# The S5 opening of a two-block transformer kernel: four projection blocks before the scan, and the gated product in halves

### What is the reference?

```python
def s5_mixer(x, w_in, lam_re, lam_im, log_dt, b_re, b_im, c_re, c_im, d_skip, w_glu, b_glu, w_out):
    u, z = jnp.split(x @ w_in, 2, axis=-1)              # 2048 -> 1024 + 1024
    dt = jnp.exp(log_dt)[:, None]
    mag = jnp.exp(lr * dt); ar = mag * jnp.cos(li * dt); ai = mag * jnp.sin(li * dt)
    ...                                                 # bbar from ar, ai, b_re, b_im
    bu_r = jnp.einsum('lbgc,gpc->lbgp', ug, bbar_r); bu_i = ...
    _, _, h_r, h_i = lax.associative_scan(..., axis=0)  # over the 256 positions
    y = C_re h_r - C_im h_i + d_skip * u
    g = jax.nn.gelu(y)
    y = g * jax.nn.sigmoid(g @ w_glu + b_glu)
    return (y * jax.nn.silu(z)) @ w_out

def memory_cross_attention(h, m, w_q, w_kv, w_o, q_g, k_g):   # m = rms_norm(mem, g)
    kv = (m @ w_kv).reshape(b, nm, 2, N_X_HEADS, X_HEAD_DIM)
    ...
```

### What was edited?

Eight things are done together:

- loads: the blocks of x and the first two weight blocks alternate; 17 rows of constants are loaded from ScalarE's queue; the loads of B, C and the position table go from the start of GpSimd's program to behind the landing of x;
- the turned constants go to a bank of the second accumulator pair, right after the turn of x, and are copied as soon as possible; the numbers that only later layers need are computed after the gate (`later_numbers`) and after `kv[1]` (`last_numbers`);
- the scan begins after four blocks of u; the other four head the list of items, and four of the scan's half steps take two items;
- u is copied out of the accumulator by ScalarE and no longer by VectorE;
- the mean squares of the memory rows are made by ScalarE (Square with a sum along the row), and ScalarE scales all of these rows, where VectorE did the statistics and half of the rows;
- the last memory block stands ahead of the last `s5_outputs`;
- the gate's products take the first half of the gelu (four tiles) for two chunks, and then the second half; the gelu's low part moves in the arena;
- the gated tiles are split into high and low in two pieces, the first already after the third chunk.

```diff
-        S5_FILL = [1] * 29 + [0, 1, 0]
+        S5_FILL = [1, 1, 1, 2, 1, 1, 1, 2, 1, 1, 1, 2, 1, 1, 1, 2] + [1] * 13 + [0, 1, 0]
+        U_FIRST = 4
...
             at = s5_u
-            fetch(at.src(0, 0, 0), at.kt, at.block(0, 0) % SLOTS, 0, 0)
             for k in range(2):
                 cols = slice(k * D // 2, (k + 1) * D // 2)
                 sp.dma_start(xtok[:, :, cols], a["x"][0, :, cols].rearrange("(m p) d -> p m d", p=P))\
                     .then_inc(x_landed[k], 16)
-            for dst, src in rows:
+                fetch(at.src(0, 0, k), at.kt, k, k, k)
+            for dst, src in rows[ACT_ROWS:]:
                 sp.dma_start(dst, src).then_inc(consts_landed, 16)
-            for n in range(1, SLOTS):
+            for n in range(2, SLOTS):
                 fetch(at.src(0, n // 2, n % 2), at.kt, n, n, n)
...
+            pool.wait_ge(x_landed[1], 16)
+            for k, name in enumerate(("a_b_re", "a_b_im")):
+                pool.dma_start(b_raw[:, k, :].rearrange("p (j c) -> p j c", c=GROUP),
+                               a[name][0].rearrange("(j h) q c -> (h q) j c", h=2)).then_inc(b_landed, 16)
...
+            def glu_half(c, k):
+
+                ph = s5_glu
+                if k == 0 and ph.chunk0 + c >= 2:
+                    pe.wait_ge(drained[ph.pair(c)], ph.pair_uses(0, c))
+                banks = acc[:, 2 * ph.pair(c):2 * ph.pair(c) + 2, 0:T]
+                pe.wait_ge(l_made, 2 * ph.block(c, 0) + 1 + k)
+                pe.wait_ge(act_l, split_steps(S_GELU) + 1 + k)
+                s = ph.block(c, 0) % SPLIT_SLOTS
+                high, low = (w[:, s, :].rearrange("p (t n) -> p t n", t=ph.kt) for w in (wH, wL))
+                half = ph.kt // 2
+                for f in range(ph.cols // P):
+                    for t in range(half * k, half * (k + 1)):
+                        for n, (x, w) in enumerate(((geluH, high), (geluL, high), (geluH, low))):
+                            ins = pe.matmul(banks[:, f, :], w[:, t, f * P:(f + 1) * P], x[:, t, :],
+                                            start=t == 0 and n == 0, stop=t == ph.kt - 1 and n == 2)
+                ins.then_inc((halves_done, blocks_done)[k], 1)
...
-            items = join(block_steps(s5_z), *(join(mem_turn(l), block_steps(kv_mem[l][0], TURN_MEM[l]),
+            items = join(u_blocks, block_steps(s5_z), *(join(mem_turn(l), block_steps(kv_mem[l][0], TURN_MEM[l]),
                                                    block_steps(kv_mem[l][1])) for l in range(DEPTH)))
-            pe.wait_ge(cols_copied, 3)
             s5_turn(0)
             next(items)
-            pe.wait_ge(lam_exp, 1)
             s5_inputs(0)
             alternate(s5_steps(), items, S5_FILL)
+            next(items)
             s5_outputs(HALVES - 1)
-            next(items)
-            pe.wait_ge(act_l, split_steps(S_GELU + 1))
-            dense(s5_glu)
+            for c in range(0, s5_glu.body, 2):
+                glu_half(c, 0)
+                glu_half(c + 1, 0)
+                glu_half(c, 1)
+                glu_half(c + 1, 1)
             dense(s5_out, splits=[S_GLU])
...
+                act.wait_ge(mem_landed, 16)
+                for m in range(MT):
+                    if m > 0:
+                        act.wait_ge(mem_squares, m)
+                    act.activation(zT5[:, :, :].rearrange("p a t -> p (a t)"), hs[:, m, :], ACT.Square,
+                                   accum_out=row_sums[:, m, 0:1]).then_inc(mem_squares, 1)
...
+                for _ in block_steps(s5_u, lambda i, c, src: act.activation(
+                        uT[:, bass.ds(i * 4 + 2 * c, 2), :], src, ACT.Identity)):
...
             next(items)
+            act.wait_ge(gelu_done, 1)
+            act.wait_ge(y_ready, HALVES - 1)
+            split_piece(S_GELU, 0)
             s5_gelu(1)
-            split(S_GELU, gelu_done)
+            act.wait_ge(gelu_done, 2)
+            split_piece(S_GELU, 1)
...
-            dense(s5_glu, glu_gate)
-            await_chunks(act, kv_mem[1][1])
-            split(S_GLU, glu_mixed)
+            for c, _ in enumerate(block_steps(s5_glu, glu_gate)):
+                if c == 2:
+                    await_chunks(act, kv_mem[1][1])
+                    act.wait_ge(glu_mixed, 1)
+                    split_piece(S_GLU, 0)
+            act.wait_ge(glu_mixed, 2)
+            split_piece(S_GLU, 1)
...
-                dve.wait_ge(mem_landed, 16)
-                row_stats(hs, 0)
...
-                row_stats(hs, 1)
-                chain.settle()
-                mean_of_squares(False)
+                yield
+                dve.wait_ge(mem_squares, 2)
+                dve.tensor_copy(mean_sq[:, :], row_sums[:, :, 0:1].rearrange("p m o -> p (m o)")).then_inc(ms_ready, 1)
                 yield
                 row_scale(RMS_MEM)
-                scale_rows(hs)
...
             next(items)
+            split_piece(S_GELU, 0)
             s5_sum(SSM_TILES - 1)
-            split(S_GELU)
+            split_piece(S_GELU, 1)
...
+                if c == 2:
+                    split_piece(S_GLU, 0)
+            split_piece(S_GLU, 1)
+            later_numbers()
             residual(s5_out, ALPHA)
```

More of the change, by code:

```diff
@@ L171, in program @@
             ffn_tmp = over.enter_context(nc.sbuf_tensor("ffn_tmp", [P, 3, 2, T], F32))
-            geluL = over.enter_context(nc.sbuf_tensor("geluL", [P, 8, T], F32R))
         geluH = hidL[:, 8:16, :]
@@ L180, in program @@
             outL = over.enter_context(nc.sbuf_tensor("outL", [P, FT, T], F32R))
+        with ExitStack() as over:
+            over.enter_context(nc.sbuf_tensor("below_gelu", [P, 10752], F32))
+            geluL = over.enter_context(nc.sbuf_tensor("geluL", [P, 8, T], F32R))
         xoH, xoL = hidH[:, 8:8 + XH, :], hidH[:, 12:12 + XH, :]
@@ L301, in program @@
         ldt_landed, b_landed, ln_landed = sem("ldt_landed"), sem("b_landed"), sem("ln_landed")
+        step_sizes, mem_squares = sem("s5_step_sizes"), sem("mem_squares_summed")
         pad_landed, pad_stored, bias_landed = sem("pad_landed"), sem("pad_stored"), sem("bias_landed")
@@ L590, in drain_chunk @@
             first = 2 * ph.pair(c)
-            src = acc[:, first, :].rearrange("p (f t) -> p f t", t=T) if ph.style == "feat" else \
+            src = acc[:, first:first + 2, 0:T] if ph is s5_glu else \
+                acc[:, first, :].rearrange("p (f t) -> p f t", t=T) if ph.style == "feat" else \
                 acc[:, first:first + 2, :]
@@ L639, in program @@
         assert len(rows) == N_CONST
+        ACT_ROWS = 17
         block = ctx.enter_context(nc.Block())
@@ L731, in _ @@
                                pattern=[[-1, P]], channel_multiplier=1).then_inc(ident_made, 1)
[L732 to L737, removed]
             for at in (GRID - 1, 3 * GRID - 1):
@@ L786, in _ @@
             pool.engine_nop().then_inc(masks_made, 1)
[L787 to L793, removed]
+            pool.wait_ge(x_landed[1], 16)
+            for k, name in enumerate(("a_b_re", "a_b_im")):
+                pool.dma_start(b_raw[:, k, :].rearrange("p (j c) -> p j c", c=GROUP),
+                               a[name][0].rearrange("(j h) q c -> (h q) j c", h=2)).then_inc(b_landed, 16)
+            for k, name in enumerate(("a_c_re", "a_c_im")):
+                pool.dma_start(c_raw[:, k, :].rearrange("p (f q) -> p f q", q=STATES),
+                               a[name][0].rearrange("(f g) c q -> (g c) f q", f=8)).then_inc(b_landed, 16)
+            pool.dma_start(rpb_pad[:, GRID - WIN_C:GRID - WIN_C + RPB_C],
+                           a["na_rpb_2"][0].rearrange("h r c -> (h r) c")).then_inc(pad_landed, 16)
             def widen(i):
@@ L825, in _ @@
             phase(0)
-            phase(1)
+            pool.wait_ge(b_landed, 64)
+            pool.tensor_scalar(c_raw[:, 1, :], c_raw[:, 1, :], -1.0, None, ALU.mult).then_inc(c_signed, 1)
+            pool.wait_ge(c_signed, 1)
             pool.wait_ge(bbar_ready, 1)
             widen(0)
+            phase(1)
             widen(1)
+            pool.wait_ge(pad_landed, 16)
+            pool.dma_start(rpb_dram, rpb_pad[:, :]).then_inc(pad_stored, 16)
             for q in range(2, HALVES):
@@ L1217, in _ @@
             turn(TURN_X, xtok)
-            blocks = block_steps(s5_u, TURN_X)
-            next(blocks)
             pe.wait_ge(consts_landed, 16 * N_CONST)
             pe.wait_ge(s5_dt, 1)
[L1222 to L1231, removed]
+            second = acc[:, 2 * s5_u.pair(1), :]
+            pe.transpose(second[:, 0:P], rowsA[:, :], ident[:, :])
+            pe.transpose(second[:, P:2 * P], rowsB[:, :], ident[:, :])
+            pe.transpose(second[:, 2 * P:3 * P], rowsC[:, :], ident[:, :]).then_inc(cols_turned, 1)
+            u_blocks = block_steps(s5_u, TURN_X)
+            next(u_blocks)
+            next(u_blocks)
+            pe.wait_ge(cols_copied, 3)
+            for _ in range(U_FIRST - 2):
+                next(u_blocks)
             def s5_turn(i):
@@ L1245, in s5_inputs @@
```

(96 more changed lines are left out.)

11 lines of the change are left out of this document (removed).

### What does the profiler show before the change?

How to read it: one execution, slowest core, us unless ns; L and a number is a source line. 1 busy time by engine, 2 the same in 40 slices (tenths; PEclk the granted TensorE clock), 3 DMA queues, 4 the chain that set the end, 5 groups by cost and what they waited for, 6 DMA issues and landing times.

```text
span 3674.7 us, 47996 instructions
## 1 busy us (share of the span) xinstructions
PE 3554.3 (97%) x20133; PEld 3069.1 (84%) x20133; DVE 2225.3 (61%) x2908; ACT 1682.6 (46%) x2272; POOL 234.4 (6%) x236
## 2 busy tenths in 40 slices
PE   7888999999999999999999999999999999999999
PEld 7767788999977887888888888888878888888887
DVE  6997644555657555666555555565656665555554
ACT  4444434655645433455444434444434544344343
POOL 3662000000000020000000000000000000000000
PEclk9999999999999999999999999999999999999999
DMA  8334566555555564446656666666424566666664
GB/s 219 99 100 159 155 187 169 149 155 151 143 194 155 180 171 138 149 149 183 193 190 189 184 195 183 190 177 184 132 97 138 147 187 192 194 185 185 193 185 148
DMA packets 859479, 613.12 MB, mean 167 GB/s; under 512 B 10402, under 2 KB 752401, under 8 KB 858240
## 3 DMA queue, kind: packets, MB, share of 16 engines
q1 hardware_dynamic: 857168, 602.24, 56.3%
q0 software_dynamic: 2096, 7.81, 0.8%
HBM read 607.85 MB, written 2.16 MB: 166 GB/s over the span
## 4 chain that ended last, share of the span: by engine, by line
PE 88%; DVE 6%; ACT 2%; POOL 2%; issue 1%; DMA 0%; SPq 0%; DVEq 0%; ACTq 0%
PE acc L996 29%; PE acc L1011 28%; PE acc L1013 14%; PE acc L1027 10%; PE psC L1209 2%; DVE wL L2186 1%; PE psA L1178 1%; PE psA L1154 1%; PE psB L1192 1%; DVE arena L2621 1%; POOL arena L815 1%; DMA xtok<-in_x 0%; PE psA L1313 0%; ACT wH L1538 0%; ACT arena L1510 0%
## 5 line engine op out<-in xcount | busy, mean ns | idle before, releaser
L2186 DVE TENSOR_TENSOR wL<-ring,wH 128x1024 fp32r<-128x1024 f32 x1128 | 1369.0, 1237 | 823.3 <-ACT wH L1538 818.1
L1538 ACT CAST wH<-ring 128x1024 fp32r<-128x1024 f32 x1128 | 1160.0, 1049 | 987.5 <-PE acc L1013 480.6
L1011 PE MATMUL acc<-act,wH 128*128 128x512 f32 x4480 | 1587.9, 399 | 3.1 <-DVE wL L2186 1.5
L1013 PE MATMUL acc<-act,wL 128*128 128x256 f32 x4480 | 1252.5, 280 | 0.0
L1011 PEld LDWEIGHTS acc<-act,wH 128*128 128x128 f32 x4480 | 841.7, 188 | 211.1 <-DVE act L2126 3.3
L1013 PEld LDWEIGHTS acc<-act,wL 128*128 128x128 f32 x4480 | 845.2, 189 | 2.7 <-issue 1.9
L1027 PE MATMUL acc<-act,wH 128*128 128x256 f32 x2560 | 480.7, 290 | 8.5 <-DVE wL L2186 8.5
L1027 PEld LDWEIGHTS acc<-act,wH 128*128 128x128 f32 x2560 | 408.0, 195 | 12.8 <-DVE wL L2186 9.9
L996 PE MATMUL acc<-wH,act 128*128 128x512 f32 x1152 | 369.6, 397 | 8.5 <-DVE act L2178 7.7
L996 PE MATMUL acc<-wH,hidH 128*128 128x512 f32 x960 | 367.7, 392 | 3.4 <-DVE outL L2170 3.4
L1027 PE MATMUL acc<-act,wL 128*128 128x256 f32 x1280 | 365.7, 286 | 0.0
(11 more groups left out here) (357 smaller groups left out, 2794.6 us busy)
## 6 DMA issues: line engine op xcount, KB each, us to landing
ring<-in_w_ffn_in SPq DMA_DIRECT2D x176, 1024.0 KB, 5.8
ring<-in_w_ffn_out SPq DMA_DIRECT2D x88, 1024.0 KB, 5.2
ring<-in_b_w_in SPq DMA_DIRECT2D x64, 1024.0 KB, 6.4
ring<-in_w_in_ab SPq DMA_DIRECT2D x56, 1024.0 KB, 5.5
ring<-in_w_in_c SPq DMA_DIRECT2D x48, 1024.0 KB, 5.8
ring<-in_kv_w SPq DMA_DIRECT2D x24, 1024.0 KB, 5.7
ring<-in_a_w_in SPq DMA_DIRECT2D x16, 1024.0 KB, 7.5
ring<-in_w_xkv SPq DMA_DIRECT2D x16, 1024.0 KB, 5.3
```

The costliest lines, as they stand in the source:

```text
L1011: pe.matmul(bank.rearrange("p (h t) -> p h t", h=2), high[:, t, :], act2[:, t, :, :], start=t == 0, stop=False)
L1013: ins = pe.matmul(bank[:, T:2 * T], low[:, t, :], xH[:, t, :], start=False, stop=t == ph.kt - 1)
L1538: act.copy(wH[:, split_slot, cols], ring[:, slot, cols]).then_inc(h_made, 1)
L2186: dve.tensor_tensor(wL[:, split_slot, cols], ring[:, slot, cols], wH[:, split_slot, cols].bitcast(F32), ALU.subtract).then_inc(l_made, 1)
```

### How long did it take before?

| | |
|---|---|
| median of 3 runs | 3680.58 us |
| profiled execution: time / span | 3676.4 us / 3674.7 us |
| TensorE busy | 3554.3 us (97%) |
| VectorE busy | 2225.3 us (61%) |
| ScalarE busy | 1682.6 us (46%) |
| GpSimd busy | 234.4 us (6%) |
| mean granted clock of TensorE | 0.988 of full |

### Did it help?

About level: a run takes 0.38% less time than it did.

| | before | after |
|---|---|---|
| median | 3679.21 us (6 runs, 3675.61 to 3682.85) | 3665.22 us (6 runs, 3661.36 to 3670.02) |
| ratio | | 0.9962, 95% interval 0.9952 to 0.9971 |
| profiled execution: time / span | 3676.4 / 3674.7 us | 3670.02 / 3668.3 us |
| VectorE busy | 2225.3 us | 2212.4 us |
| first scan step starts (VectorE's first product) | 87.57 us | 56.17 us |

The kernel is 14.0 us faster; 25 were forecast. The spans of the two profiled executions are only 6.4 us apart: the one after is the slowest of its six, and what follows the output product took 5.7 us longer in it. So the stages are compared up to that point, where the traces show 397.48 - 385.35 = 12.1 us.

A forecast was written before the change was run, and what follows sets the result against it. The prediction took VectorE's work plus its early idle time, not TensorE, to bound the scan's end; 18.5 + 5.7 + 3.8 - 3 = 25 us gained gave 3655 us, range 3641 to 3669.

The forecast's parts named there:

- 18.5 us at the scan's end: Scan: it ends 18 to 19 us earlier, from about 10.5 of VectorE's work and about 8 of its idle time.
- 6.5 us in the gate and the output product: After the scan: 5.7 for memory block and gate, plus 3.8 at the output product, less 3 for VectorE's mixing.
- TensorE does not set the pace: First 350 us: from 155 to 315 us VectorE is busy 157.07 of 160 us, TensorE 133.12.
- the end of the scan is VectorE's work plus its early idle time: Scan: less VectorE work ahead of its end and less early idle time end it 18 to 19 us earlier.
- the 10.5 of the sum: Up to the scan's end: VectorE work taken off, statistics 4.7, copies of u 2.8, scaling and constants put off 3.
- the 8 of the sum: Up to the scan's end: VectorE idle time saved by x landing earlier and the scan beginning after four blocks, about 8 us.
- x lands some 4 us earlier: Opening loads: without the small loads beside it x lands some 4 us earlier, part of about 8 us idle time saved.
- The memory block hides in the wait for the last scan products: Scan's end: TensorE's memory block, 5.68 us, put ahead, fits in its 7.6 us wait; 5.7 together with the gelu half.
- half of the gelu keeps the gate supplied: Gate: its products can go on with half of the gelu; 5.7 us gained together with the hidden memory block.
- The halves meet VectorE's mixing, which I charge with 3: Gate: the interleaved halves meet VectorE's mixing between the weight splits, a cost of 3 us.
- 3.8 goes: Output product: of its 3.9 us wait for the split of the gated tiles, 3.8 us goes.
- The strongest way to slower: First scan steps: ScalarE's added steps and late B and C loads lose about 35 us, giving 3690 us; slower: 0.03.

### Why was the prediction right in direction and its gain 11 us too large?

The forecast was 3655 us, 25 us less than before, with a range of 3641 to 3669; the kernel took 3665.22 us against 3679.21, a ratio of 0.9962 (0.9952 to 0.9971). "Faster" was right. The sum was 18.5 us at the scan's end and 6.5 us in the gate and the output product. The traces show 11.4 and 0.75.

**Main cause of the gain.** The S5 scan ends 11.4 us earlier (304.63 instead of 316.01 us), and 8.0 of that is a shorter opening, not the early start of the scan. With all eight blocks of u put back ahead of the scan, and the rest of the change kept, the scan took 228.4 us as before, but it began 7.9 us earlier (79.66 instead of 87.57) and ended 8.0 us earlier than in the kernel before. Between 24 us and the first scan step TensorE was then busy 55.66 of 55.66 us, where before it was busy 57.83 of 63.57. Of the 5.7 us that it stood idle there before, 4.7 were waits for low parts of weights, the longest (2.0 us) behind VectorE's arithmetic on the constants. The early start adds the other 3.4 us in the traces; by the medians (3671.24 against 3665.22 us) it is worth 6.0, and where the difference arises is not shown.

**The step that failed: "TensorE does not set the pace", so "the end of the scan is VectorE's work plus its early idle time".** VectorE's work up to the scan's end fell by 14.3 us, more than the 10.5 of the sum. Its idle time ahead of the first step fell by 10.8 us, more than the 8 of the sum. But in the scan, where the sum counted on no change, it rose by 13.6, from 5.0 to 18.6 us. The premise was read from 155 to 315 us, where TensorE is busy 133.12 of 160 us. From 24 us to the first step it is busy 57.83 of 63.57 us, and in the first two scan steps of the variant with eight blocks first it is busy all of the 28.3 us, VectorE 28.0. That is why the two things that rested on it brought less:

- Taking work from VectorE. With the copies of u, the memory rows' statistics and half of their scaling put back on VectorE, 9.0 us of busy time, the scan ended 3.7 us later, all of it lost ahead of the first step. The exchange is 0.4 for 1, not 1 for 1.
- Beginning the scan after four blocks. It was to fill gaps, and the four blocks were charged nothing in the scan. Against the variant with eight blocks first, it brought the first step 23.5 us forward, 5.9 for each block, and the scan took 248.5 us instead of 228.4: 20.1 us more, 5.0 each, for a net gain of 3.4 us. VectorE's own time in the scan shows the 20.1 us as 6.4 more of work and 13.7 more of idle time, 12.4 of them waits for ScalarE's cosines. In the first five steps of the changed scan, which took 85.8 us instead of 73.2, TensorE is busy 81.3, so there was hardly any idle time for these blocks. Putting the doubled half steps in pairs changed nothing (249.2 us): a step with two extra blocks was 11.6 us longer. The other 7.4 us were lost in the later steps, and no run isolates their cause.

**The place of a block in the step.** How much the order alone can cost was shown at a fixed number of blocks. With the list of other work one item ahead of the scan's half steps, the scan took 249.3 instead of 228.4 us, and the kernel 3692.45 us, slower than before (ratio 1.0031, 1.0021 to 1.004). In 12 steps of the scan instead of 4 ScalarE drained a chunk (copied a finished product out of the accumulator), and so waited for TensorE, right ahead of the cosines that VectorE needs; VectorE's waits for them rose from 2.7 to 28.4 us. Spreading the doubled half steps over the whole scan did the same in part (29.3 us of such waits, 3676.37 us). The Trainium skill, "PSUM — Partial Sum Buffer", section "Engine vs sequencer instructions", says that the queues of ScalarE, VectorE and GpSimd are strictly first in, first out; the traces agree: with the list one item ahead the cosines started at 98.67 us, right behind a drain at 98.18 that had waited 3.27 us for TensorE. This order alone does not explain the 20.1 us of the changed kernel, though: with the doubled half steps in pairs its waits for cosines fell from 15.1 to 5.9 us, one of 7.3 us for the high part of a weight took their place, and the scan was no shorter.

**"x lands some 4 us earlier."** It lands 7 us earlier (13.3 instead of 20.3 us), but the constants, now turned ahead of the first block, hold TensorE for 6.7 us; the first product of u starts at 24.27 us against 23.96. With the loads put back as before, the scan ended 1.8 us later.

**"The memory block hides in the wait for the last scan products" and "half of the gelu keeps the gate supplied": 5.7.** Right: that wait fell from 7.6 to 0.5 us, and the gate's first product came 3.6 us after the scan's end instead of 8.9, a gain of 5.4.

**"The halves meet VectorE's mixing, which I charge with 3", and "3.8 goes" at the output product.** The charge was mis-sized. With the gate's halves interleaved over two chunks, the stretch from the scan's end to the last drain of the output product took 80.7 us, against 81.5 before, so nearly all of the 9.5 us expected there was given back. With the products taken chunk by chunk, and everything else kept, it took 73.6 us, 7.9 less than before, and the kernel 3656.49 us (ratio 0.9939, 0.9926 to 0.9951). The interleaving therefore cost about 7.2 us, not 3: the gate from its first to its last product took 29.4 us with it and 24.2 without (23.2 before), and the output product from there to its last drain 47.8 and 45.8 (49.3 before). It wants the second weight block's low part 2.9 us after the first product instead of 5.8, and releases two chunks almost at once, whose sigmoids, mixing and weight splits then queue up: TensorE stopped for 2.5, 0.95 and 0.5 us in the gate, and for 2.1 and 1.5 us in the output product.

**The strongest way to slower, late loads and ScalarE's added steps holding back the first scan steps.** It came only in small. ScalarE's second pass over the memory rows lies in the first scan step, which took 16.2 us instead of 13.4; VectorE waited 2.75 us at its end for the cosines behind that pass and a switch of ScalarE's tables. No trace shows more of the 35 us feared.

**What stays open.** How the 7.9 us of the opening divide among the constants' new place, the numbers put off and the work moved to ScalarE was not run one by one. Putting VectorE's work back cost 3.7 us and putting the loads back 1.8; that leaves some 2 to 3 us for the constants if the parts add up, which is argued and not shown. Nor was a list tried that places the four blocks in the later steps without shifting the items behind them.

### What carries over to other kernels?

Before an early start is credited with the idle time of one engine, look at the busy time of every engine in the very stretch that the work moves to: the moved blocks went into steps where both TensorE and VectorE were full already (28.3 and 28.0 of 28.3 us), and four blocks bought 3.4 us by the traces. In a hand-woven list on in-order engines, one item of shift can cost more than the whole change gains (20.9 us here), so look at what each engine waits for right ahead of the instruction that others need. Interleaving two products to start on half an operand halves the time until the second weight block is wanted and bunches what follows; check that the producers keep that pace.

### What did the runs show of the hardware?

A switch of ScalarE's tables cost 1.28 us and nothing beside it in this stretch. ScalarE's timeline of the kernel after, in the second step of the scan:

```profile
66.89 2.19 ACT L1783 ACTIVATE arena<-arena,rstd 128x1024 f32<-128x1024 f32 x2
69.10 1.28 ACT L1805 ACT_TABLE_LOAD   x1
70.39 0.63 ACT L1805 ACTIVATE arena<-arena 128x512 f32<-128x512 f32 x1
```

The work before ends at 66.89 + 2.19 = 69.08 us and the next function starts at 70.39. The Trainium skill, "ScalarE: Activation LUTs", section "What ACT_TABLE_LOAD costs", gives 1283 ns for the load, which agrees, and a further 1380 ns of drain, 2.66 us together; here no such gap is seen, and the 1.3 us measured decide.
